# Two small resident blocks are allocated ahead of the big buffers, so that the gather ring starts at a multiple of 2048 bytes

## The chip, the cores and the metric

The kernel runs on one core of a Trainium2 chip. The metric is the device time of one execution in microseconds (us). Three runs of the kernel before took 4134.09, 4136.24 and 4139.62 us, the median is 4136.24 us.

## The reference

Two layers of a diffusion trunk process 128 context tokens and 512 latent tokens of width 1024, in float32. Layer 0 has a mixer of gated linear recurrence and windowed attention, layer 1 a bidirectional RG-LRU. Each layer ends with PEER, which is where the bytes are. For each token and each of 8 heads it picks 16 of 16,384 experts, and each expert is a row of `u` and a row of `v`:

```python
def _peer(h, w_q, keys, u, v):
    def blk(xb):                                   # 128 tokens
        ...
        sc, pos = lax.top_k(cand, PEER_TOPK)       # 16 of 256 candidates
        eidx = jnp.take_along_axis(cidx, pos, axis=-1)
        g = jax.nn.softmax(sc, axis=-1)
        act = jax.nn.gelu(jnp.einsum('thkd,td->thk', u[eidx], xb))
        return jnp.einsum('thk,thkd->td', g * act, v[eidx])
```

There are 640 tokens x 8 heads x 16 experts x 2 layers = 163,840 chosen rows, each of 2 x 1024 numbers of four bytes, that is 8192 bytes; together 1342 MB.

## The kernel before, in words

The first half millisecond is the even mixer: modulation, the HGRN2 heads and the attention, with the functions `modulation`, `hgrn` and `attention`. Everything after it is `trunk`, which holds PEER of both layers and the odd mixer, interleaved.

In `trunk` the 640 tokens are five blocks of 128, one token to a partition. The work of PEER is cut into 80 units (layer, head, block) and each unit into 16 picks, so there are 1280 picks numbered `g`. One pick is one chosen row for each of the block's 128 tokens, fetched by one gather: an indirect DMA of 128 rows of 8192 bytes, issued by GpSimd (POOL), from the table `uv` in HBM into one slot of `ring`:

```python
ring = sb("ring", [P, RING, 2 * D])                       # RING = 10 slots of 8192 bytes a partition
pool.wait_ge(slot_free, before + 1)                       # the pick that had the slot is summed up
pool.indirect_dma_start(ring[:, slot, :], None, uv[:, :], ...).then_inc(landed[slot], 16)
dve.tensor_tensor_reduce(u_rows, u_rows, HY[:, b, :], ...)               # dot of the u half with the token
dve.tensor_scalar(diag[:, g % NDIAG, :], ident[:, :], acts[...], gate[...], ALU.mult, ALU.mult)
pe.matmul(acc..., diag[rows, g % NDIAG, rows], ring[rows, slot, D + c * 512:...])  # four of them; then slot_free + 1
```

So a pick goes round a loop. POOL issues the gather (L1342) as soon as the slot's last user is done; the row lands; VectorE (DVE) takes the dot product of its first half with the token (L1849); ScalarE (ACT) makes the gelu of it (L1430); DVE puts gelu times gate on the diagonal of a matrix (L1858); TensorE (PE) multiplies the second half of the row by that diagonal and adds it up in PSUM (L2182), and that frees the slot. Ten slots let up to ten picks be under way. In some stretches fewer slots serve, because the upper slots hold weights or the odd mixer's arrays. The order of the work on each engine is fixed by a table of due picks in the code.

Beside the gathers SyncE (SP) and ACT issue plain loads: 1 MB weight pieces into `wbuf`, rows of scale and shift into `G1`, `A2`, `B2`, keys into `keys`. In the even mixer SP loads `att_wm`, 2 MB a transfer, 16,384 bytes a partition (L767), and `chan` is filled with 52-byte runs (L1292). Finished blocks of the output go from `HY` to HBM, 4096 bytes a partition (L1323).

Where a tensor lies: the allocator hands out addresses within a partition in the order in which the code opens the tensors, each rounded up to 32 bytes, and takes the space back at the end of its `with`. `build` opens `X`, `ident`, `iota16`, `HY`, `HT`, which live to the end. `even_mixer` opens `condz` (1120 bytes, the conditioning vectors laid out for the modulation's products, L116) and `sel` (32 bytes, a selection matrix) and its other tensors behind them, and gives all back; `trunk` then opens `ring` first, at the address at which `condz` had been.

Of the kernel before, what the change touches and what calls it, by code (L numbers as in the profile page):

```python
# [7 lines left out]
F32 = mybir.dt.float32  # L8
# [6 lines left out]
P = 128  # L15
D = 1024
KD = D // P
# [89 lines left out]
QUAD = 4  # L107
STRIP = 32
ROWS = 2 * QUAD
# [11 lines left out]

def modulation(nc, X, HY, HT, ident, condz, sel, wfb, wqvg, watt, io):

    def body(sb, ps, sem):
# [25 lines left out]
        with nc.Block() as block:  # L150
# [12 lines left out]
            def _(act):  # L163
# [9 lines left out]
                def root_mean_square(b):  # L173
                    act.wait_ge(x_in[b], 16)
                    act.activation(HY[:, b, :], X[:, b, :], ACT.Square, accum_out=ss[:, b:b + 1]).then_inc(squared, 1)
                    act.wait_ge(squared, b + 1)
# [36 lines left out]
            def _(dve):  # L213
# [9 lines left out]
                def normalise(b):  # L223
                    dve.wait_ge(rooted, b + 1)
                    dve.reciprocal(rs[:, b:b + 1], rt[:, b:b + 1]).then_inc(inverted, 1)
                    dve.wait_ge(inverted, b + 1)
                    dve.tensor_scalar(HY[:, b, :], X[:, b, :], rs[:, b:b + 1], None, ALU.mult).then_inc(scaled, 1)

# [40 lines left out]
            def _(pe):  # L269
# [16 lines left out]
                def turn(b):  # L286
# [3 lines left out]
                    for k in range(KD):  # L290
                        one = pe.transpose(tp[b % 2][:, k * P:(k + 1) * P], HY[:, b, k * P:(k + 1) * P], ident[:, :])
                    one.then_inc(turned, 1)
# [736 lines left out]
    phase(nc, "att", body)  # L1029


def even_mixer(nc, X, HT, YT, ident, io):
    with ExitStack() as ctx:
        condz = ctx.enter_context(nc.sbuf_tensor("condz", [P, KD, QUAD - 1 + STRIP], F32))
        sel = ctx.enter_context(nc.sbuf_tensor("sel", [P, ROWS], F32))
        watt = ctx.enter_context(nc.sbuf_tensor("watt", [P, KD, 6 * P], F32))
        with ExitStack() as heads:
            wfb = heads.enter_context(nc.sbuf_tensor("wfb", [P, KD, 2 * P], F32))
            wqvg = heads.enter_context(nc.sbuf_tensor("wqvg", [P, KD, 3 * P], F32))
            modulation(nc, X, YT, HT, ident, condz, sel, wfb, wqvg, watt, io)  # L1040
            hgrn(nc, HT, YT, wfb, wqvg, watt, ident, io)
        attention(nc, HT, YT, watt, ident, condz, sel, io)
# [87 lines left out]

def trunk(nc, X, HY, HT, ident, iota16, io):
    def body(sb, ps, sem):
# [123 lines left out]
        with nc.Block() as block:  # L1256
            @block.sync
            def _(sp):
# [61 lines left out]
                for b in range(NB):  # L1320
                    sp.wait_ge(e_ready, NB + b + 1)
                    dst = io["y_sample"][0, b * P:(b + 1) * P, :] if b < SB else io["y_prompt"][0, :, :]
                    sp.dma_start(dst, HY[:, b, :]).then_inc(y_out, 16)  # L1323
                sp.wait_ge(ends_out, 32)
# [1108 lines left out]
def build(nc, io):  # L2433
    with ExitStack() as ctx:
        X = ctx.enter_context(nc.sbuf_tensor("X", [P, NB, D], F32))
        ident = ctx.enter_context(nc.sbuf_tensor("ident", [P, P], F32))
        iota16 = ctx.enter_context(nc.sbuf_tensor("iota16", [P, TOPK], F32))
        HY = ctx.enter_context(nc.sbuf_tensor("HY", [P, NB, D], F32))
        HT = ctx.enter_context(nc.sbuf_tensor("HT", [P, KD, T], F32))
        constants(nc, iota16)  # L2440
        even_mixer(nc, X, HT, HY, ident, io)
        trunk(nc, X, HY, HT, ident, iota16, io)


def constants(nc, iota16):
    with nc.Block() as block:
        @block.gpsimd
        def _(pool):
            pool.iota(iota16[:, :], pattern=[[1, TOPK]], base=0, channel_multiplier=0,
                      allow_small_or_imprecise_dtypes=True)  # L2450
# [76 lines left out]
```

## Time and profile before

| | before |
|---|---|
| median of three runs | 4136.24 us |
| the profiled execution | 4134.77 us, of it the span 4133.1 us |
| PE, DVE, ACT, POOL busy | 72%, 73%, 29%, 37% |
| DMA moved | 1492.24 MB, 361 GB/s over the span |
| gathers of rows (queue q0) | 1342.34 MB, 80.0% of the time of the 16 DMA engines |

The span is the time from the first instruction to the last. Busy shares are means over stages that differ, so the stages have to be looked at one by one. "DMA share" is the time that packets took as a share of the time of 16 DMA engines; at 1.00 all sixteen carry packets without a gap. A packet is one contiguous run of bytes: 8192 bytes in a gather, one per partition, and each of 16 engines carries eight of them and one small packet for the semaphore.

### The profile page before, as it was taken

To read this page: it belongs to the slowest core of one execution; us is meant where nothing else is said; L and a number is where in the kernel's file an instruction comes from. 1 tells how busy PE (TensorE), PEld (TensorE's weight loads), DVE (VectorE), ACT (ScalarE), POOL (GpSimd) and SP (SyncE) were. 2 spreads that over 40 slices of the span, in tenths; PEclk is the share of its full clock that TensorE was granted. 3 is DMA by queue.
4 is the path that set the end of the run, shared out by engine and by line. 5 is a ranking of instruction groups with operands and counts; after the bars stand their busy time and mean duration, and the time that the engine had idled before them with its cause. 6 is when DMAs were issued, how large, how long until landed. Compare 5 with 4: busy or idle time off the path is not lost.

```text
span 4133.1 us, 46698 instructions
## 1 busy us (share of the span) xinstructions
PE 2979.7 (72%) x15354; PEld 1043.3 (25%) x15354; DVE 3001.9 (73%) x7553; ACT 1195.8 (29%) x2879; POOL 1524.1 (37%) x1322
## 2 busy tenths in 40 slices
PE   7888788767667667665997876776767767665565
PEld 4664442211111111111332321222122212221111
DVE  3332458878788878787667778787888878788776
ACT  3230522212121212124585222243242322122111
POOL 0000014444445444443233444344444434444442
PEclk8999998888788787777998887887878778777776
DMA  4006469999999999999889999999999999999997
GB/s 160 31 28 261 201 244 384 420 421 420 419 419 407 413 415 407 409 411 366 314 303 349 349 380 419 419 418 406 401 406 418 407 420 403 421 412 421 420 419 302
DMA packets 228514, 1492.24 MB, mean 361 GB/s; under 512 B 25644, under 2 KB 48988, under 8 KB 55608
## 3 DMA queue, kind: packets, MB, share of 16 engines
q0 software_dynamic: 184640, 1342.34, 80.0%
q1 hardware_dynamic: 35360, 131.17, 8.2%
q10 hardware_dynamic: 8280, 15.86, 1.0%
q8 instruction: 116, 1.90, 0.2%
q14 instruction: 118, 0.97, 0.1%
HBM read 1485.91 MB, written 3.37 MB: 360 GB/s over the span
## 4 chain that ended last, share of the span: by engine, by line
DMA 27%; DVE 23%; PE 21%; issue 11%; ACT 4%; POOL 1%; DVEq 1%; ACTq 0%; POOLq 0%
DMA trunk_ring<-in_uv,trunk_index 27%; PE trunk_acc L2182 11%; DVE trunk_ring L1849 5%; DVE trunk_diag L1858 3%; PE trunk_qp L2139 2%; PE trunk_qp L2093 2%; PE trunk_q L2132 1%; PE trunk_qp L2219 1%; DVE trunk_onehot L1820 1%; DVE trunk_onehot L1824 1%; DVE trunk_pick L1827 1%; DVE trunk_work L1785 1%; PE trunk_acc L2219 1%; DVE trunk_besti L1790 1%; PE trunk_sc L2156 1%
## 5 line engine op out<-in xcount | busy, mean ns | idle before, releaser
L2182 PE MATMUL trunk_acc<-trunk_ring,trunk_diag 64*64 64x512 f32 x10240 | 1751.7, 783 | 1047.4 <-DVE trunk_diag L1858 999.3
L1342 POOL DMA_INDIRECT trunk_ring<-in_uv,trunk_index x1280 | 1505.1, 1176 | 2110.6 <-PE trunk_acc L2182 1915.9
L1849 DVE CUSTOM_DVE_ANT_0 trunk_ring<-trunk_ring,HY 128x1024 f32<-128x1024 f32 x1280 | 1562.5, 1222 | 525.3 <-DMA trunk_ring<-in_uv,trunk_index 501.8
L1430 ACT ACTIVATE trunk_acts<-trunk_dots 128x1 f32<-128x1 f32 x1280 | 256.1, 202 | 2338.0 <-DVE trunk_dots L1849 2335.7
L2182 PEld LDWEIGHTS trunk_acc<-trunk_ring,trunk_diag 64*64 64x64 f32 x10240 | 343.1, 158 | 2273.9 <-DVE trunk_diag L1858 1991.7
L1858 DVE TENSOR_SCALAR trunk_diag<-ident,trunk_acts,trunk_gate 128x128 f32<-128x128 f32 x1200 | 412.0, 343 | 58.4 <-ACT trunk_acts L1430 58.4
L2139 PE MATMUL trunk_qp<-HT,trunk_wbuf 128*128 128x512 f32 x448 | 276.5, 702 | 0.0
L1430 ACT ACT_TABLE_LOAD x138 | 177.1, 1283 | 2.4
L1423 ACT ACTIVATE trunk_tmp<-trunk_acc 64x512 f32<-64x512 f32 x264 | 155.2, 588 | 6.6 <-PE trunk_acc L2182 3.8
L2139 PEld LDWEIGHTS trunk_qp<-HT,trunk_wbuf 128*128 128x128 f32 x448 | 72.7, 204 | 209.3 <-issue 209.3
L2093 PE MATMUL trunk_qp<-trunk_ring,HY 128*128 128x512 f32 x224 | 108.2, 620 | 0.0
L1849 DVE DVE_READ_ACCUMULATOR2_ANT trunk_dots<- 128x1 f32 x1280 | 104.2, 81 | 0.0
L1412 ACT ACT_TABLE_LOAD x80 | 102.6, 1283 | 1.4
L2132 PEld LDWEIGHTS trunk_q<-HT,trunk_wbuf 128*128 128x128 f32 x768 | 94.7, 201 | 29.9 <-issue 28.6
L2132 PE MATMUL trunk_q<-HT,trunk_wbuf 128*128 128x128 f32 x768 | 99.0, 288 | 2.3 <-ACT HT L1383 2.3
L444 POOL COPY hgrn_Vm<-hgrn_V 64x640 f32<-64x640 f32 x8 | 5.7, 715 | 252.8 <-ACT hgrn_V L473 252.5
L1866 DVE TENSOR_TENSOR trunk_tmp<-trunk_tmp,trunk_G 128x1024 f32<-128x1024 f32 x66 | 80.4, 1219 | 6.1 <-ACT trunk_tmp L1423 5.9
L1782 DVE MAX8 trunk_best<-trunk_sc 128x8 f32<-128x128 f32 x160 | 39.4, 288 | 59.8 <-PE trunk_sc L2156 59.5
L1868 DVE TENSOR_TENSOR X<-X,trunk_tmp 128x1024 f32<-128x1024 f32 x66 | 80.8, 1225 | 2.3
L594 PE MATMUL hgrn_D<-HT,wfb 128*128 128x512 f32 (+1 forms) x256 | 73.0, 444 | 7.8 <-POOL hgrn_tri L435 7.8
L614 PE MATMUL hgrn_D<-wqvg,HT 128*128 128x256 f32 x320 | 69.7, 379 | 0.0
L614 PEld LDWEIGHTS hgrn_D<-wqvg,HT 128*128 128x128 f32 x320 | 60.5, 190 | 8.0
(329 smaller groups left out, 2831.5 us busy)
## 6 DMA issues: line engine op xcount, KB each, us to landing
att_wm<-in_w_mod SPq DMA_DIRECT2D x20, 2048.0 KB, 11.2
trunk_wbuf<-in_w_q SPq DMA_DIRECT2D x24, 1024.0 KB, 9.6
trunk_ring<-in_uv,trunk_index POOLq DMA_INDIRECT x1280, 17.5
trunk_wbuf<-in_w_lru SPq DMA_DIRECT2D x16, 1024.0 KB, 25.1
trunk_wbuf<-in_w_rg SPq DMA_DIRECT2D x8, 1024.0 KB, 8.5
mod_wmod<-in_w_mod SPq DMA_DIRECT2D x6, 1024.0 KB, 13.6
wqvg<-in_w_hgrn_qvg SPq DMA_DIRECT2D x4, 1536.0 KB, 6.4
wfb<-in_w_hgrn_fb SPq DMA_DIRECT2D x4, 1024.0 KB, 4.9
```

The lines of the kernel that those rows point to most:

```text
L614: last = pe.matmul(dst, HT[:, k, b * P:(b + 1) * P], wqvg[:, k, P:3 * P], start=(k == 0), stop=(k == KD - 1))
L1342: pool.indirect_dma_start(ring[:, slot, :], None, uv[:, :], bass.IndirectOffsetOnAxis(ap=index[:, u % 2, s:s + 1], axis=0), element_offset ...
L1412: act.activation(expo[:, :], top[:, :], ACT.Exp, bias=negtop[:, 0:1], accum_out=total[:, 0:1]).then_inc(exp_done, 1)
L1423: last = act.activation(tmp[r * HALF:(r + 1) * HALF, c * 512:(c + 1) * 512], acc[acc_of(u)][c * HALF:(c + 1) * HALF, r * 512:(r + 1) * 512 ...
L1430: act.activation(acts[:, j:j + 1], dots[:, j:j + 1], ACT.Gelu_apprx_tanh).then_inc(act_done, 1)
L1849: dve.tensor_tensor_reduce(u_rows, u_rows, HY[:, b, :], 1.0, 0.0, ALU.mult, ALU.add, dots[:, j:j + 1]).then_inc(dot_done, 1)
L1858: dve.tensor_scalar(diag[:, g % NDIAG, :], ident[:, :], acts[:, j:j + 1], gate[:, u % 2, g % TOPK:g % TOPK + 1], ALU.mult, ALU.mult).then_ ...
L2093: last = pe.matmul(dst[:, lo:lo + 512], HY[:, b, k * P:(k + 1) * P], weights_of(k)[:, lo:lo + 512], start=(k == 0), stop=(k == KD - 1), sk ...
L2132: last = pe.matmul(q0[:, half * P:(half + 1) * P], wq[:, k * 2 * P + half * P:k * 2 * P + (half + 1) * P], HT[:, k, b * P:(b + 1) * P], st ...
L2139: return pe.matmul(qp[:, half * LS:(half + 1) * LS], wq[:, k * 2 * P + half * P:k * 2 * P + (half + 1) * P], HT[:, k, 0:LS], start=(k == 0 ...
L2182: last = pe.matmul(acc[acc_of(u)][c * HALF:(c + 1) * HALF, r * 512:(r + 1) * 512], diag[rows, g % NDIAG, rows], ring[rows, slot, D + c * 5 ...
L2219: last = pe.matmul(psum(i), w[:, k * 2 * P + c * P:k * 2 * P + (c + 1) * P], HT[:, k, tokens], start=(k == 0), stop=(k == KD - 1), skip_gr ...
```

## The change

`condz` and `sel` are opened in `build`, between `iota16` and `HY`, and are passed to `even_mixer`. `sel` is 56 numbers wide, of which the first `ROWS` = 8 are used. Nothing else is edited.

```diff
-def even_mixer(nc, X, HT, YT, ident, io):
+def even_mixer(nc, X, HT, YT, ident, condz, sel, io):
     with ExitStack() as ctx:
-        condz = ctx.enter_context(nc.sbuf_tensor("condz", [P, KD, QUAD - 1 + STRIP], F32))
-        sel = ctx.enter_context(nc.sbuf_tensor("sel", [P, ROWS], F32))
         watt = ctx.enter_context(nc.sbuf_tensor("watt", [P, KD, 6 * P], F32))
...
         iota16 = ctx.enter_context(nc.sbuf_tensor("iota16", [P, TOPK], F32))
+        condz = ctx.enter_context(nc.sbuf_tensor("condz", [P, KD, QUAD - 1 + STRIP], F32))
+        sel = ctx.enter_context(nc.sbuf_tensor("sel", [P, 56], F32))
         HY = ctx.enter_context(nc.sbuf_tensor("HY", [P, NB, D], F32))
         HT = ctx.enter_context(nc.sbuf_tensor("HT", [P, KD, T], F32))
         constants(nc, iota16)
-        even_mixer(nc, X, HT, HY, ident, io)
+        even_mixer(nc, X, HT, HY, ident, condz, sel[:, 0:ROWS], io)
         trunk(nc, X, HY, HT, ident, iota16, io)
```

The instructions of every engine and their order stay as they are, word for word; only line numbers differ. What changes is addresses. The two blocks take 1120 + 224 = 1344 bytes ahead of `HY`, and so `HY`, `HT` and all that `trunk` opens move up by 1344 bytes. The tensors of the even mixer lose the 1152 bytes in front of them and move up by 1344 - 1152 = 192. `X`, `ident` and `iota16` stay. The remainders tell how far a tensor starts behind the last multiple:

| tensor | start before | mod 256 | mod 2048 | start after | mod 256 | mod 2048 |
|---|---|---|---|---|---|---|
| `X` | 16512 | 128 | 128 | 16512 | 128 | 128 |
| `ident` | 36992 | 128 | 128 | 36992 | 128 | 128 |
| `HY` | 37568 | 192 | 704 | 38912 | 0 | 0 |
| `HT` | 58048 | 192 | 704 | 59392 | 0 | 0 |
| `ring`, slot 0 | 78528 | 192 | 704 | 79872 | 0 | 0 |
| `wbuf0` | 178880 | 192 | 704 | 180224 | 0 | 0 |
| `tmp` | 211648 | 192 | 704 | 212992 | 0 | 0 |
| `diag` | 215744 | 192 | 704 | 217088 | 0 | 0 |
| `chan` | 225408 | 128 | 128 | 226752 | 192 | 1472 |
| `att_wm`, first of three | 159808 | 64 | 64 | 160000 | 0 | 256 |
| `watt` | 79680 | 64 | 1856 | 79872 | 0 | 0 |

The slots of the ring are 8192 bytes apart, so all ten have the remainder of the first.

## Rows read from the trace of the kernel before

**Rows 1.** Page, 40 slices of the span: DMA busy tenths, GB/s.
```profile
DMA  4006469999999999999889999999999999999997
GB/s 160 31 28 261 201 244 384 420 421 420 419 419 407 413 415 407 409 411 366 314 303 349 349 380 419 419 418 406 401 406 418 407 420 403 421 412 421 420 419 302
```

**Rows 2.** Windows, seven stretches: each engine's busy us and count, clock, DMA share, GB/s.
```profile
0.00:600.00 600.00, 500.70 (x2628) 312.38 (x2632) 225.82 (x567) 170.35 (x335) 33.66 (x55) 0.92 0.39 149
600.00:700.00 100.00, 80.40 (x422) 29.09 (x418) 76.30 (x179) 28.86 (x67) 37.44 (x35) 0.91 0.93 356
700.00:1400.00 700.00, 481.63 (x2555) 126.76 (x2551) 570.03 (x1469) 153.54 (x425) 329.39 (x269) 0.83 1.01 418
1400.00:1900.00 500.00, 329.07 (x1740) 82.18 (x1736) 408.74 (x1044) 121.01 (x327) 233.32 (x194) 0.77 1.01 410
1900.00:2450.00 550.00, 447.39 (x1994) 165.21 (x1994) 393.51 (x883) 282.73 (x600) 186.53 (x157) 0.90 0.89 334
2450.00:4116.00 1666.00, 1136.91 (x6016) 327.02 (x6019) 1323.44 (x3411) 434.14 (x1120) 703.79 (x613) 0.78 1.00 411
4116.00:4133.00 17.00, 3.60 (x16) 0.70 (x16) 4.10 (x5) 5.20 (x9) 0.00 (x0) 0.60 0.08 31
```

**Rows 3.** Waits of DVE, 700 to 1900 us: total us, times, longest.
```profile
DVE trunk_ring L1849 <- DMA trunk_ring<-in_uv,trunk_index: 177.0, 183, 2.0
```

**Rows 4.** DMA issues by line, 700 to 1900 us: count, median us to landing.
```profile
trunk_ring<-in_uv,trunk_index POOLq DMA_INDIRECT x463, 18.5
```

**Rows 5.** DMA issues by line, 2450 to 4116 us.
```profile
trunk_ring<-in_uv,trunk_index POOLq DMA_INDIRECT x613, 17.7
```

**Rows 6.** DMA by queue, 900 to 1000 us: packets, MB, share of 16 engines.
```profile
q0 software_dynamic: 5747, 41.86, 100.7%
```

**Rows 7.** DMA by queue, 350 to 360 us, loads into `att_wm` alone.
```profile
q1 hardware_dynamic: 299, 4.31, 100.6%
```

**Rows 8.** DMA by queue, 3703 to 3708 us: q1 stores a block of `HY`.
```profile
q0 software_dynamic: 219, 1.58, 75.4%
q1 hardware_dynamic: 143, 0.52, 25.4%
```

**Rows 9.** DMA by queue, 3824.5 to 3829 us: q1 stores a block of `HY`.
```profile
q1 hardware_dynamic: 144, 0.52, 28.6%
```

**Rows 10.** DMA by queue, 534 to 536 us: q1 loads 52-byte runs into `chan`.
```profile
q1 hardware_dynamic: 875, 0.04, 30.1%
```

**Rows 11.** Instructions on two tiles, whole span: duration ns min/median/max, first and last start.
```profile
L1849 DVE CUSTOM_DVE_ANT_0 trunk_ring<-trunk_ring,HY x1280: 1207/1224/1300, 564.3 to 4114.4; 128x1024 f32<-128x1024 f32 x183
L1858 DVE TENSOR_SCALAR trunk_diag<-ident,trunk_acts,trunk_gate x1200: 332/343/580, 575.7 to 4115.9; 128x128 f32<-128x128 f32 x172
```

**Rows 12.** Page, costliest groups: count, busy us, mean ns.
```profile
L1866 DVE TENSOR_TENSOR trunk_tmp<-trunk_tmp,trunk_G 128x1024 f32<-128x1024 f32 x66 | 80.4, 1219 | 6.1 <-ACT trunk_tmp L1423 5.9
L1868 DVE TENSOR_TENSOR X<-X,trunk_tmp 128x1024 f32<-128x1024 f32 x66 | 80.8, 1225 | 2.3
```

## The prediction

> **What bounds the kernel now.** I read the slices first, then windows by stage, then the waits and the DMA issues, and last the DMA queues of short windows. In the slices the reader is to see that the DMA engines are full from about 620 us to the end, and that the rate stands at 400 to 421 GB/s in most of that time [rows 1]. The windows give the stages: 700 to 1400, 1400 to 1900 and 2450 to 4116 us, together 2866 us, have a DMA share of 1.01, while the busiest computing engine, DVE, has 570.03 of 700, 408.74 of 500 and 1323.44 of 1666 us, 79 to 82% [rows 2]. From 1900 to 2450 us the share is 0.89 and PE is the busiest engine with 447.39 of 550 us; before 600 us it is 0.39 [rows 2].
>
> The waits agree: between 700 and 1900 us the dot product at L1849 waits 177.0 us for rows to land [rows 3], and a gather takes 18.5 us from issue to landing [rows 4] though 463 gathers in 1200 us come every 2.59 us, so some seven stand in the queue. GpSimd's waits for free slots are therefore no loss there: a slot that came free earlier would lengthen the queue. In 2866 us, then, the time is the number of packets times the time of one packet, and nothing else.
>
> **The change part by part.** No instruction is added, removed or moved, so there is no instruction to price. The two blocks stay in memory to the end, and nothing needs their place. What is left is the price of an address, at four places: packets that gathers write, packets of plain loads and stores, operands of the engines, and the first 600 us.
>
> *The packets of the gathers.* First, how much one nanosecond is worth. The full stretches hold 463 + 613 = 1076 gathers [rows 4, 5]; each brings 8 packets of 8192 bytes to each engine, so 8608 packets stand one behind the other, and 1 ns on a packet is 8.6 us, or 0.21% of the time. That is also about what a measurement of this kernel can tell from no change (0.2%), so the question is whether a packet changes by more than 1 ns.
>
> No packet into an aligned ring is in this trace, so I split a packet's time into a part per byte and a part per packet. A start behind a boundary can cost once per packet, not per byte, so it must sit in the second part.
> - 16,384-byte packets, to `att_wm` (remainder 64 of 256): 4.31 MB is 263 of them, 36 are small ones for semaphores, at some 10 ns each (by the last of these points); 1.006 x 16 x 10 us less 0.4 us, by 263, is 610.5 ns [rows 7].
> - 4096-byte packets, from `HY` (remainder 192): 25.4% of 80 us less 15 small ones, by 128, is 157.6 ns [rows 8], and 28.6% of 72 us less 16, by 128, is 159.7 ns [rows 9]. I take the middle, 158.6 ns.
> - The line through both: (610.5 - 158.6) / 12,288 is 36.8 ns for 1000 bytes, and 8.0 ns is left for the packet.
> - 52-byte packets: 30.1% of 32 us by 875 is 11.0 ns, of which 1.9 ns are bytes, so 9.1 ns are per packet [rows 10]. Most of these lie within one block of 256 bytes and have no boundary to cross.
>
> So a long packet with a bad start pays 8.0 ns beside its bytes and a short one, for which a start hardly matters, 9.1 ns. Nothing is left over that the start would cost.
>
> By the same line 8192 bytes should take 309.3 ns. The gather's take more: 41.86 MB is 5110 packets, 637 are small ones, and 1.007 x 1600 us less 6.4 us, by 5110, is 314.1 ns [rows 6]. These 4.8 ns, which the gathers alone pay, are unexplained. They could come from many places, and the start of the slot is one.
>
> What a bad start could cost by bytes can be said in the same terms. The slot lies 192 bytes behind a multiple of 256; were these carried too, that is 192 x 0.0368 = 7.1 ns a packet and 61 us in all. But then the 16,384-byte packets would carry 16,448 bytes and the stores, which read from such a start, 4288, and the line through the two would leave -0.8 ns a packet, where the 52-byte packets show 9.1.
>
> A rule speaks for this cost. The Trainium skill, in "DMA: Bandwidth & Descriptors", section "How a descriptor splits into AXI transactions", says that a transaction has to start at a multiple of 256 bytes, and that a descriptor which starts behind one pays for the bytes in front of it too. It tells this of reads; the ring is written. By the rule the change would gain those 61 us, by the rows nothing; the stores read from `HY`, and their rows disagree with it.
>
> The ends for this term: down to the bytes alone, 314.1 - 301.3 = 12.8 ns, which is -110 us; upward I allow that the 4.8 ns double, +41 us. I take 0, because the row nearest to the question (52-byte packets against long ones) leaves nothing.
>
> *Other packets.* Plain loads into `wbuf`, `G1`, `tmp`'s neighbours and `keys` have q1's and q10's small part of the bytes; of 1492 MB, 1342 are gathers. Their ends are a tenth of those above. I take 0.
>
> *Operands.* All that `trunk` opens, and `HY` and `HT`, move together by 1344 bytes, so their distances from each other stay. Only `X`, `ident` and `iota16` stand still. The operations that mix the two kinds can be compared already: L1866 has both operands at remainder 704 of 2048 and takes 1219 ns, L1868 reads and writes `X` at 128 beside `tmp` at 704 and takes 1225 ns [rows 12]. That is 6 ns for another remainder, and there are 66. L1858 reads `ident` and takes 343 ns in the median, L1849 1224, each with its minimum within 17 ns of that [rows 11]. If L1858 became 17 ns slower or faster, 1200 of them would be 20 us of DVE, but in the full stretches DVE stands idle 130, 91 and 343 us [rows 2], which covers their share. Without that cover, between 1900 and 2450 us, 157 gathers [rows 2] make 157 x 17 ns = 3 us either way. I take 0.
>
> *The first 600 us.* All there moves by 192 bytes and the DMA share is 0.39 [rows 2]. I take 0, and 1 us for either end.
>
> The sum is 0 on the profiled execution's 4134.8 us (span 4133.1). That execution is 1.5 us under the median of 4136.2; I give the median.
>
> **The rivals.**
>
> *The gather's own 4.8 ns go away.* Then 8608 x 4.8 ns = 41 us: 4095 us. If only 2 of them go, 17 us: 4119. For it: the gathers pay them and the stores beside them in the same microseconds do not [rows 6, 8]. Against it: a gather differs from a store in much else, as its descriptors are written by GpSimd and its rows lie at random in HBM. DVE would follow: at 41 us less it would be 1 to 2% busier, from 82%.
>
> *The start costs its 192 bytes.* 8608 x 7.1 ns = 61 us: 4075 us. For it: 16,384-byte packets move at 431 GB/s by the row (4.31 MB in 10 us), the gathers at 419 (41.86 in 100 us), as if the gathers carried more [rows 6, 7]. Against it: the -0.8 ns above, and that a part per packet explains the same two rates.
>
> That is what the Trainium skill's rule named above makes of the ring, if it holds for writes.
>
> *The packets become slower.* The mechanism is contention between the gathers' writes and the engines' reads: each slot, each half of a slot that PE and DVE read, and `HY` begin at one remainder, now 0, and writes and reads of the same start could meet in the same part of memory. If the 4.8 ns double, 41 us are lost: 4177 us. It decides from the first nanosecond, since the DMA has no slack. For it: something already adds 4.8 ns. Against it: these tensors had one common remainder before, 704, and the distances stay; L1849, which reads and writes the ring while rows land, has 1207 to 1300 ns in 1280 instances [rows 11], which shows no such meetings.
>
> *The change does not do what it says.* The addresses say that it does: 79,872 is 39 x 2048, and 8192 apart all ten slots keep it.
>
> **How the numbers follow.** No packet time changes by 1 ns: 0.62. The 4.8 ns go in whole or part: 0.18; the start costs its 192 bytes, or more goes: 0.06; so faster 0.24. Slower packets, or an operand effect in the stretch where PE leads: 0.14. The forecast alone spans 4128 to 4144 us, 0.2% to either side. The range goes down to 4100, which takes in most of the partial gains and leaves out about 0.10, and up to 4152, +1.8 ns a packet, which leaves out about 0.07.
>
> **What would show it.** In the profile after, the windows named above should again give 418, 410 and 411 GB/s at a share of 1.01, and the queue in a window of gathers alone 314 ns a packet, within 1 ns. If that packet takes 309 ns, the rival of 4.8 ns is right, and the rate in the best slices is 427 and not 421; at 307 it is the 192 bytes, and 16,384-byte packets in `att_wm` (then at a multiple of 256) must drop by 2 ns as well. A gain or a loss with packets of 314 ns would prove my view of the bound wrong, and it should then be looked for between 1900 and 2450 us. DVE's L1849 and L1858 should keep their medians of 1224 and 343 ns, and L1868 its mean of 1225 ns.

## The result: 1% faster, and the packets of the gathers 4.6 ns shorter in the mean

The changed kernel takes 4094.5 us (median of four runs, 4083.9 to 4101.2) against 4137.9 us for the kernel before (four runs), a ratio of 0.989 with a 95% interval of 0.987 to 0.992. I had forecast no change, and the measured time lies below the range. The profiled execution after took 4098.0 us, its span 4096.3 us, 36.8 us less than the one before.

Here are the stages of the changed kernel, in windows that answer to [rows 2] (the columns are the same):

```profile
0.00:600.00 600.00, 501.24 (x2608) 313.33 (x2608) 222.24 (x558) 170.20 (x334) 32.25 (x53) 0.91 0.38 147
700.00:1400.00 700.00, 481.32 (x2584) 127.17 (x2585) 580.75 (x1493) 158.03 (x432) 336.88 (x272) 0.84 1.01 425
1400.00:1900.00 500.00, 333.98 (x1768) 83.71 (x1760) 414.71 (x1055) 123.26 (x333) 230.60 (x193) 0.78 1.00 414
1900.00:2450.00 550.00, 453.00 (x2004) 165.94 (x2004) 393.99 (x889) 282.34 (x597) 186.47 (x160) 0.89 0.89 336
2450.00:4076.00 1626.00, 1122.68 (x5954) 322.28 (x5953) 1307.94 (x3375) 428.92 (x1108) 687.93 (x609) 0.77 1.00 418
```

The reader is to see that the DMA is as full as before, at 1.00 to 1.01, but moves 425, 414 and 418 GB/s in the three full stretches where it had moved 418, 410 and 411 [rows 2]. Where it is not full, from 1900 to 2450 us, the rate stays (336 against 334).

The queue of the gathers in the changed kernel, 900 to 1000 us (packets, MB, share of 16 engines), answers to [rows 6]:

```profile
q0 software_dynamic: 5823, 42.39, 100.5%
```

42.39 MB is 5175 packets of 8192 bytes, 648 are small ones: (1.005 x 1600 us - 6.5 us) / 5175 is 309.5 ns, where it had been 314.1. This is the whole result: 8608 packets one behind the other, by 4.6 ns, are 40 us. The 4.6 ns are a mean. By the trace's single records of this window, 99.8% of the packets in the changed kernel take 309 ns; before, 7% did, 48% took 312 ns and 22% took 318 to 325 ns.

The engines did nothing else than before. DVE's two lines, in the changed kernel (duration ns min/median/max, first and last start), answer to [rows 11], with line numbers two lower:

```profile
L1847 DVE CUSTOM_DVE_ANT_0 trunk_ring<-trunk_ring,HY x1280: 1210/1224/1299, 568.3 to 4077.6; 128x1024 f32<-128x1024 f32 x183
L1856 DVE TENSOR_SCALAR trunk_diag<-ident,trunk_acts,trunk_gate x1200: 334/343/559, 579.6 to 4079.1; 128x128 f32<-128x128 f32 x172
```

The two sums on the page, out<-in, count, busy us, mean ns, which answer to [rows 12]:

```profile
L1864 DVE TENSOR_TENSOR trunk_tmp<-trunk_tmp,trunk_G 128x1024 f32<-128x1024 f32 x66 | 80.4, 1219 | 6.1 <-ACT trunk_tmp L1421 5.9
L1866 DVE TENSOR_TENSOR X<-X,trunk_tmp 128x1024 f32<-128x1024 f32 x66 | 80.9, 1226 | 2.3
```

Medians of 1224 and 343 ns, means of 1219 and 1226: the same. The row of L1847 holds the best measure of the change: from the first dot product to the last it is 4077.6 - 568.3 = 3509.3 us, where it had been 4114.4 - 564.3 = 3550.1 [rows 11], 40.8 us less. The start of the first dot product is not steady: in fourteen profiles of kernels that differ only in addresses or in such details it lies anywhere between 560.7 and 570.8 us. In the table below this stretch from first to last dot product stands as "trunk".

DVE's wait for landing rows between 700 and 1900 us answers to [rows 3]:

```profile
DVE trunk_ring L1847 <- DMA trunk_ring<-in_uv,trunk_index: 157.4, 173, 1.9
```

It went from 177.0 to 157.4 us. DVE's next longest wait in that stretch is 12.6 us, where it had been 13.0, so no other wait took its place.

### The profile page after: what moved, and what is told of

The parts are those of the page before. It is cut to its first block, busy times and chain, and to the rows that moved or that the text cites. A ratio compares the mean times of both kernels' runs of the same rounds, so it can differ in the third digit from the quotient of the medians.

```text
span 4096.3 us, 46698 instructions
## 1 busy us (share of the span) xinstructions
PE 2980.3 (73%) x15354; PEld 1043.3 (25%) x15354; DVE 2999.7 (73%) x7553; ACT 1196.3 (29%) x2879; POOL 1512.6 (37%) x1322
## 4 chain that ended last, share of the span: by engine, by line
DMA 25%; DVE 23%; PE 22%; issue 11%; ACT 5%; POOL 1%; DVEq 1%; ACTq 0%; POOLq 0%
DMA trunk_ring<-in_uv,trunk_index 25%; PE trunk_acc L2180 11%; DVE trunk_ring L1847 5%; DVE trunk_diag L1856 3%; PE trunk_qp L2137 2%; PE trunk_qp L2091 2%; PE trunk_q L2130 1%; POOL trunk_ring L1340 1%; PE trunk_qp L2217 1%; DVE trunk_onehot L1818 1%; DVE trunk_onehot L1822 1%; DVE trunk_pick L1825 1%; PE trunk_acc L2217 1%; DVE trunk_work L1783 1%; ACT L1428 1%
## 5 line engine op out<-in xcount | busy, mean ns | idle before, releaser
L1847 DVE CUSTOM_DVE_ANT_0 trunk_ring<-trunk_ring,HY 128x1024 f32<-128x1024 f32 x1280 | 1563.1, 1222 | 473.8 <-DMA trunk_ring<-in_uv,trunk_index 451.0
L1847 DVE DVE_READ_ACCUMULATOR2_ANT trunk_dots<- 128x1 f32 x1280 | 105.0, 82 | 0.0
L1864 DVE TENSOR_TENSOR trunk_tmp<-trunk_tmp,trunk_G 128x1024 f32<-128x1024 f32 x66 | 80.4, 1219 | 6.1 <-ACT trunk_tmp L1421 5.9
L1866 DVE TENSOR_TENSOR X<-X,trunk_tmp 128x1024 f32<-128x1024 f32 x66 | 80.9, 1226 | 2.3
```

The costliest lines, as they stand in the source:

```text
L1847: dve.tensor_tensor_reduce(u_rows, u_rows, HY[:, b, :], 1.0, 0.0, ALU.mult, ALU.add, dots[:, j:j + 1]).then_inc(dot_done, 1)
```

## The experiments

All in one table first. "Blocks" is how many blocks of 256 bytes a gathered row touches where it is written; its least is 32. The packet's time is worked out as above, from 900 to 1000 us. Each ratio is to runs of the kernel before that were taken with that kernel; their medians lie between 4137.2 and 4140.2 us.

| kernel | start mod 256, bytes | blocks | packet ns | trunk us | median us | ratio to before (95%) |
|---|---|---|---|---|---|---|
| before | 192, 8192 | 33 | 314.1 | 3550.1 | 4137.9 | |
| changed | 0, 8192 | 32 | 309.5 | 3509.3 | 4094.5 | 0.989 (0.987 to 0.992) |
| r704 | 192, 8192 | 33 | 314.3 | 3552.7 | 4137.5 | 1.0005 (0.9996 to 1.0015) |
| ringonly | 0, 8192 | 32 | 309.4 | 3505.8 | 4093.1 | 0.990 (0.988 to 0.992) |
| r64 | 64, 8192 | 33 | 314.1 | 3550.9 | 4136.6 | 0.9999 (0.9989 to 1.0009) |
| r128 | 128, 8192 | 33 | 314.1 | 3552.2 | 4137.5 | 0.9992 (0.9982 to 1.0001) |
| r256 | 0, 8192 | 32 | 309.4 | 3505.4 | 4091.9 | 0.989 (0.987 to 0.991) |
| src64 | 0, 8192 | 32 | 309.4 | 3505.6 | 4089.2 | 0.988 (0.987 to 0.990) |
| headcut | 64, 8128 | 32 | 307.3 | 3480.3 | 4065.0 | 0.983 (0.981 to 0.984) |
| tailcut | 0, 8128 | 32 | 307.3 | 3488.1 | 4077.4 | 0.986 (0.984 to 0.988) |
| bothcut | 128, 8128 | 33 | 313.9 | 3543.1 | 4132.5 | 0.9986 (0.9976 to 0.9995) |
| mixed | 64 or 128, 8128 | 32 or 33 | 309.4 | 3513.1 | 4097.3 | 0.989 (0.987 to 0.991) |

### Is it the address of the ring?

`r704` undoes the address and leaves the rest of the change:

```diff
-        sel = ctx.enter_context(nc.sbuf_tensor("sel", [P, 56], F32))
+        sel = ctx.enter_context(nc.sbuf_tensor("sel", [P, 232], F32))
```

> The changed kernel with sel 176 numbers wider (704 bytes), so that the two blocks stay ahead but HY, HT, ring and all of trunk start at remainder 704 of 2048 again. Theory A (the start of the written slot sets the price of a gather's packet where the DMA is full): packets of 314 ns, 421 GB/s between 900 and 1000 us, 4138 us. Theory C (it is the place of the two blocks, or the even mixer's addresses): 309.5 ns, 426 GB/s, 4095 us.

Its queue of gathers, 900 to 1000 us:

```profile
q0 software_dynamic: 5749, 41.87, 100.8%
```

That is 314.3 ns a packet, and 4137.5 us: the gain is gone. Theory C falls; that two blocks live longer or lie elsewhere is worth nothing.

`ringonly` does the address of the ring alone, in the kernel before:

```diff
+        sb("pad_a", [P, 336])
         ring = sb("ring", [P, RING, 2 * D])
+        sb("pad_b", [P, 176])
         spare = ring[:, SMALL:RING, :].rearrange("p s n -> p (s n)")
```

> The kernel before with 1344 unused bytes ahead of the ring and 704 behind it: the ring at a multiple of 2048, while HY, HT, wbuf, G1, tmp, diag keep remainder 704. Theory A: nearly the whole gain, gathers' packets of 309 to 310 ns, 4095 to 4100 us; only the plain loads keep their packets. Theory D (HY, HT and the small tensors, read by the engines, make the gain): 314 ns, 4138 us.

```profile
q0 software_dynamic: 5821, 42.41, 100.5%
```

309.4 ns, 4093.1 us: all of the gain, though `HY`, `HT`, `wbuf`, `tmp` and `diag` keep their old remainders. Theory D falls, and A stands.

### Which boundary?

`r64`, `r256` and later `r128` make `sel` 72, 120 and 88 numbers wide.

> The changed kernel with sel 64 bytes wider: everything from HY on at remainder 64 of 2048. If the boundary that counts is 64 bytes or less: 309.5 ns a packet, 4095 us. If it is 128 bytes or more: 314 ns, 4138 us. If the price grows with the bytes behind the boundary (a third of 192): 311 ns, 4109 us.

> The changed kernel with sel 256 bytes wider: everything from HY on at remainder 256 of 2048. If 256 bytes or less are the boundary that counts: 309.5 ns a packet, 4095 us. If it is 512 bytes or more, 2048 among them: 314 ns, 4138 us.

> The changed kernel with sel 128 bytes wider: everything from HY on at remainder 128 of 256, so that a whole row of 8192 bytes touches 33 blocks of 256 but only 64 blocks of 128, its least. If a block has 256 bytes: 314 ns a packet, 421 GB/s, 4137 us. If it has 128: 309.5 ns, 426 GB/s, 4093 us.

The queues of gathers, 900 to 1000 us. First `r64`:

```profile
q0 software_dynamic: 5745, 41.85, 100.7%
```

Then `r256`:

```profile
q0 software_dynamic: 5822, 42.40, 100.5%
```

And `r128`:

```profile
q0 software_dynamic: 5741, 41.81, 100.6%
```

314.1, 309.4 and 314.1 ns. A remainder of 256 of 2048 is as good as 0, so 2048 is more than is needed; 128 is as bad as 64 and 192. The boundary is 256 bytes. And the price does not grow with the distance from it: at 64, 128 and 192 bytes the packet has the same 314 ns to 0.2, where a price by bytes would have spread them over 4.7 ns.

### Read or written, head or tail, or one block more?

`src64` puts 64 bytes ahead of the table of rows in HBM, so that the reading end has the bad start and the writing end a good one.

```diff
-    out["uv"] = np.concatenate([a["peer_u"], a["peer_v"]], axis=2).reshape(LAYERS * EXPERTS, 2 * D)
+    rows = np.concatenate([a["peer_u"], a["peer_v"]], axis=2).reshape(-1)
+    out["uv"] = np.concatenate([np.zeros(16, np.float32), rows, np.zeros(2 * D - 16, np.float32)]).reshape(LAYERS * EXPERTS + 1, 2 * D)
...
-                                            element_offset=unit_of(u)[0] * EXPERTS * 2 * D)\
+                                            element_offset=unit_of(u)[0] * EXPERTS * 2 * D + 16)\
```

> The changed kernel with the table of rows shifted by 64 bytes in HBM, so that each gathered row is read from 64 bytes behind a multiple of 256 and written to an aligned slot. If only the written end counts: 309.5 ns a packet, 426 GB/s, 4095 us. If the read end counts as the written one does: 314 ns, 421 GB/s, 4138 us. If the bytes in front of the start are read too (64 of them, 2.4 ns): 312 ns, 4115 us.

```profile
q0 software_dynamic: 5830, 42.44, 100.6%
```

309.4 ns: where a row is read from in HBM costs nothing here.

A whole row that starts inside a block ends inside one too, and touches 33 blocks. Three kernels with rows shorter by 64 bytes take these apart. `headcut` is the changed kernel with

```diff
-                    pool.indirect_dma_start(ring[:, slot, :], None, uv[:, :],
+                    pool.indirect_dma_start(ring[:, slot, 16:2 * D], None, uv[:, :],
...
-                    u_rows = ring[:, slot, 0:D]
-                    dve.tensor_tensor_reduce(u_rows, u_rows, HY[:, b, :], 1.0, 0.0, ALU.mult, ALU.add,
+                    u_rows = ring[:, slot, 16:D]
+                    dve.tensor_tensor_reduce(u_rows, u_rows, HY[:, b, 16:D], 1.0, 0.0, ALU.mult, ALU.add,
```

and a table of rows of 2032 numbers: the first 16 numbers of every `u` row are left out of the gather and of the dot product. `tailcut` adds a `sel` of 104 numbers, `bothcut` one of 72.

> The changed kernel, but of each u row the first 16 of 1024 numbers are left out of the gather and of the dot product: packets of 8128 bytes, rows packed without a gap in HBM, written from 64 bytes behind a multiple of 256 up to a multiple: a cut block at the head, 32 blocks touched. By its bytes such a packet takes 306.7 ns and the kernel 4075 us. If a head that starts inside a block is what costs: 311 to 312 ns, 4116 us. If it is the 33rd block that a whole row touches from a bad start: 307 ns, 4075 us.

> The same packets of 8128 bytes (the first 16 numbers of u left out) with sel 192 bytes wider, so that they are written from a multiple of 256 and end 192 bytes behind one: a cut block at the tail, 32 blocks touched. If any cut block costs: 311 to 312 ns, 4116 us. If it is the head or the 33rd block: 307 ns, 4075 us.

> The same packets of 8128 bytes (the first 16 numbers of u left out) with sel 64 bytes wider, so that they are written from 128 bytes behind a multiple of 256 and end 64 behind one: both ends cut, 33 blocks touched. By a cut head, by any cut block and by the 33rd block alike: 311 to 312 ns, 4116 us. If 128 bytes are the boundary that counts: 307 ns, 4075 us.

The queues of gathers, 900 to 1000 us. First `headcut`:

```profile
q0 software_dynamic: 5869, 42.40, 100.6%
```

Then `tailcut`:

```profile
q0 software_dynamic: 5874, 42.44, 100.7%
```

And `bothcut`:

```profile
q0 software_dynamic: 5755, 41.59, 100.8%
```

With 42.40, 42.44 and 41.59 MB in packets of 8128 bytes that is 307.3, 307.3 and 313.9 ns. A row that starts 64 bytes behind a boundary but ends on one pays nothing, nor does one that starts on a boundary and ends behind it. Only the row that touches a 33rd block pays, 6.6 ns. In every kernel here such a row also has both of its ends inside a block, so these runs do not tell one block more from two cut ends; a row of 8064 bytes from 64 bytes behind a boundary, with two cut ends and 32 blocks, was not tried. `headcut` and `bothcut` move the same bytes into the same number of partitions, and their trunk differs by 3543.1 - 3480.3 = 62.8 us; 6.6 ns times 8608 is 57. The times of 4065 and 4077 us for the two good ones hold 2 ns a packet that the missing 64 bytes save. Why `tailcut` takes 12 us more than `headcut` with packets of the same time is not shown.

### Who pays, and in which stream?

`mixed` lets the rows into even slots touch 32 blocks and those into odd slots 33.

```diff
+def late(slot):
+    return 16 * (slot % 2)
...
-                    pool.indirect_dma_start(ring[:, slot, 16:2 * D], None, uv[:, :],
+                    pool.indirect_dma_start(ring[:, slot, late(slot):late(slot) + 2 * D - 16], None, uv[:, :],
```

with the dot product and PE's products with the row also reading from `late(slot)` on, in `bothcut`.

> Packets of 8128 bytes (the first 16 numbers of u left out), of which those into even slots touch 32 blocks and those into odd slots 33; everything at remainder 64. All good took 307.5 ns by the window of 900 to 1000 us (head cut), all bad 314. If each bad packet pays for itself: the mean is 310.7 ns and the kernel takes 4099 us, half way between 4065 and 4132. If a bad packet pays only where it meets another bad one: 309 ns, 4082 us. If something shared is overrun only when nearly all are bad: 307.5 ns, 4065 to 4070 us.

```profile
q0 software_dynamic: 5828, 42.11, 100.6%
```

309.4 ns is 2.1 of the 6.6 ns, a third. The trunk, 3513.1 us, is 32.8 of 62.8 us behind `headcut`, a half, and 4097.3 us is near the 4099 of the first theory. A third to a half, then: a price that comes only when nearly all are bad is ruled out, and between the other two theories this does not decide. In the single records 54% of these packets take 307 ns, as 99.8% do in `headcut` and 5% in `bothcut`, so about half pay nothing; the records do not say into which slot a packet went.

Plain loads tell more. In the kernel before, a load into `wbuf` (start 192 behind a boundary, 33 blocks) runs beside the gathers from 732 to 748 us:

```profile
q0 software_dynamic: 633, 4.63, 69.7%
q1 hardware_dynamic: 288, 2.10, 31.5%
```

256 of the 288 packets have 8192 bytes: (0.315 x 256 us - 0.3) / 256 is 313.8 ns. The same load in `ringonly`, from the same bad start, but beside gathers with good ones, 735 to 751 us:

```profile
q0 software_dynamic: 647, 4.69, 69.6%
q1 hardware_dynamic: 288, 2.10, 31.0%
```

308.8 ns. The loads had not changed, and a third of the traffic in this window still touched 33 blocks. The single records agree: the 768 such packets between 700 and 1900 us take 314.1 ns in the mean in the kernel before and 309.1 in `ringonly`. So a load's extra block costs 5 ns beside gathers that have one too, and nothing that shows beside gathers that have none. That is against the theory in which each bad packet pays for itself, and is in line with the one in which it pays where it meets other bad ones, though that theory's 4082 us for `mixed` did not come. Whether bad gathers also slow a load that touches no extra block, no run here shows.

`plain8k` and `plain8k_good` ask whether plain loads alone pay: the 2 MB loads of the even mixer, cut into packets of 8192 bytes, with a bad start in the kernel before and a good one in the changed kernel.

```diff
-                    sp.dma_start(wm[j % WM][:, :], io["w_mod"][FIRST + j, :, :]).then_inc(wm_in[j % WM], 16)
+                    for lo in (0, 2 * D):
+                        sp.dma_start(wm[j % WM][:, lo:lo + 2 * D], io["w_mod"][FIRST + j, :, lo:lo + 2 * D]).then_inc(wm_in[j % WM], 16)
...
-                    pe.wait_ge(wm_in[j % WM], 16 * (j // WM + 1))
+                    pe.wait_ge(wm_in[j % WM], 32 * (j // WM + 1))
```

> The kernel before, with each 2 MB load into att_wm (start 64 behind a multiple of 256) split into two of 8192 bytes a partition: plain loads alone fill the DMA, all touching 33 blocks. If any full stream of such packets pays: 314 ns a packet between 350 and 360 us. If only the gathers' stream does: 309 to 310 ns. The whole kernel within 0.2% of the kernel before either way.

> The same split of the loads in the changed kernel, where att_wm starts at a multiple of 256: 309 to 310 ns a packet between 350 and 360 us by both theories; the kernel within 0.2% of the changed one, 4087 to 4103 us.

The queue of plain loads, 350 to 360 us, in `plain8k`:

```profile
q1 hardware_dynamic: 577, 4.21, 100.7%
```

And in `plain8k_good`:

```profile
q1 hardware_dynamic: 577, 4.20, 100.1%
```

By the same working 312.3 and 311.1 ns. From 440 to 450 us it is 314.9 and 310.1 ns, first `plain8k`:

```profile
q1 hardware_dynamic: 577, 4.20, 101.3%
```

Then `plain8k_good`:

```profile
q1 hardware_dynamic: 577, 4.21, 100.0%
```

Ten microseconds cut packets at both ends, so these are good to a nanosecond or two. The single packets' records, without those over 340 ns, tell more. Between 343 and 470 us they have means of 310.8 and 309.2 ns, but the 1.6 ns between them are a mean of stretches that pay nothing and stretches that pay in full. In `plain8k` the mean is 309.1 ns from 345 to 350 us, 312.9 from 355 to 360 and 313.8 from 360 to 365, and later 309.0 ns from 415 to 420 us and 313.6 from 440 to 450; in `plain8k_good` it is 309.0 ns from 440 to 450. So plain loads alone pay as much as the gathers, but only some way into a stretch in which the DMA is full. The theory that any full stream of such packets pays has its number there, and not before. The single runs took 4130.3 and 4096.0 us, as their rings say.

With packets of 16,384 bytes nothing shows in this window. The loads into `att_wm` in `r256`, from a multiple of 256, 350 to 360 us:

```profile
q1 hardware_dynamic: 295, 4.31, 100.7%
```

(161.1 us - 0.3) / 263 is 611 ns, and from the bad start it had been 610.5 [rows 7]. But a hundred microseconds later these packets pay too. From 450 to 455 us in the kernel before:

```profile
q1 hardware_dynamic: 146, 2.13, 100.1%
```

And in `r256`:

```profile
q1 hardware_dynamic: 149, 2.18, 101.8%
```

That is 614.8 and 611.1 ns; the single records have means of 614.6 and 611.0 ns.

## Why the prediction was wrong

**What bounds the kernel** was right. The time is packets times the time of one packet in 2866 us: 4.6 ns gave 40 us there, and the stretch that is not full gained nothing in its rate.

**What a nanosecond is worth** was right as well, 8.6 us. `bothcut` confirms it to a tenth, with 57 us worked out and 62.8 us measured.

**The packets of the gathers, taken at 0,** is the step that failed. "So a long packet with a bad start pays 8.0 ns beside its bytes and a short one, for which a start hardly matters, 9.1 ns. Nothing is left over that the start would cost." The numbers in it hold, but neither end of the line could show the price. The 16,384-byte packets were read from 350 to 360 us, early in a full stretch, where they pay nothing for a bad start; from 450 to 455 us they pay 3.6 ns (614.6 against 611.0). The stores go to HBM and not into a slot, and those that ran beside gathers have a median of 159 ns in the changed kernel as in the one before. From packets that paid nothing I concluded for packets that pay 4.6 ns (314.1 against 309.5). The same paragraph had the price in front of it: the gathers took 4.8 ns more than the line, I called it unexplained, and I gave its going 0.18. The row nearest to the question was not the 52-byte packet. It was the gather's own, which stood off the line.

**The other packets** were not worth 0 either. The load into `wbuf` paid 5 ns a packet in the kernel before, so the gathers were not alone in paying; in `ringonly`, where its own start stayed bad, it paid them no longer. In time this is the small part that I bounded.

**Operands and the first 600 us** were right: all four lines of DVE kept their times, and the first dot product moves by ten microseconds from kernel to kernel without a pattern.

**The rival of 4.8 ns** had it all: 4095 us, 309 ns a packet, 427 GB/s in the best slices. Measured: 4094.5 us, 309.5 ns, and in the slices of the changed kernel

```profile
GB/s 149 42 30 241 209 237 367 426 427 426 426 425 416 416 422 412 421 417 373 302 318 334 356 375 425 425 421 425 407 406 426 405 426 406 427 411 426 426 426 318
```

with 425 to 427 where [rows 1] have 419 to 421. What I held against it, that a gather differs from a store in much else, was true and beside the point: the other differences stayed and the 4.8 ns went.

**The rival of 192 bytes** was half right. The Trainium skill, "DMA: Bandwidth & Descriptors", section "How a descriptor splits into AXI transactions", has the boundary of 256 bytes, and `r128` and `r256` agree with it. It counts the price in bytes fetched in front of the start, on the reading side. There the runs disagree: a bad start of the read from HBM costs nothing (309.4 ns in `src64`), and the same 4.6 ns go for 64, 128 and 192 bytes. What fits, at the written end, is its other count, the number of transactions: rows with 33 pay, and rows with 32 do not, whichever one end is cut.

**The slower packets** did not come. The engines' reads never showed, as L1847's 1210 to 1299 ns say.

What stays open is why the 33rd block costs 4.6 to 6.6 ns in a full stream and nothing in the first microseconds of one, or for a load among good gathers. A start at the reading end may count where the row comes from SBUF: the 128 packets of the last store from `HY`, after the gathers, have a mean of 162.2 ns before and 162.4 in `ringonly`, 159.3 in `r64` and 158.7 in the changed kernel. Neither was tried further.

## What to carry to other kernels

Where the DMA is full, give each buffer that rows are gathered into a start and a row length in multiples of 256 bytes, or more exactly, see that no row touches one block of 256 bytes more than its length needs. It cost no instruction here, gave 1%, and small tensors opened ahead of a buffer can put it off such a boundary, as the kernel before shows. When a resource is full, take the price of its unit from that very stream, well into it, and treat a difference to the same unit elsewhere as a cost that some edit may remove.

## What the runs showed of the hardware that I had not expected

- A written row of 8192 bytes that touches 33 blocks of 256 bytes takes 314 ns in the mean in a full stream of gathers, and 309.4 ns with 32; with 8128 bytes 313.9 against 307.3. With 33 blocks single packets spread from 309 to 325 ns; with 32 nearly all take 309.
- Starting inside a block is free if the row ends on a boundary (307.3 ns), and so is reading from HBM 64 bytes off one (309.4 ns).
- A plain load with a bad start took 313.8 ns a packet beside bad gathers and 308.8 ns beside good ones.
- Plain loads alone pay too, but not from the first: 309.1 ns a packet from 345 to 350 us of `plain8k`, 313.8 ns from 360 to 365 us.
